# Preparing the dense phase of a hybrid decoder step while the prompt attention drains, with its second normalisation in another order

**Trace summary.** One profiled execution on the slowest core, in us unless ns is written; L12 is line 12 of the kernel. 1 busy time (PEld: TensorE's weight loads), 2 busy tenths in 40 slices (PEclk: granted clock), 3 DMA queues, 4 the chain that ended last, 5 costly groups with the idle time before them and its releaser, 6 DMA issues. The chain is left out here.

```text
span 1809.4 us, 32328 instructions
## 1 busy us (share of the span) xinstructions
PE 1717.5 (95%) x10749; PEld 1530.3 (85%) x10749; DVE 1090.9 (60%) x2482; ACT 956.3 (53%) x1644; POOL 873.9 (48%) x508
## 2 busy tenths in 40 slices
PE   7999999999899999999999968998897999999998
PEld 5888888899788888888888847887886989899897
DVE  6746556331588888887888878885533524324251
ACT  5444444332377888887888768896223312222230
POOL 1614334200257878878778647764341343433332
PEclk9999999999999999999999988999898999999999
DMA  7377684735899999999999876310643657575652
GB/s 234 127 263 241 216 288 153 218 110 135 262 340 345 335 338 359 334 334 357 340 353 327 298 224 159 82 47 28 218 158 139 255 232 277 212 276 217 270 223 108
DMA packets 190955, 426.72 MB, mean 236 GB/s; under 512 B 24201, under 2 KB 85514, under 8 KB 189394
## 3 DMA queue, kind: packets, MB, share of 16 engines
q1 hardware_dynamic: 185330, 414.24, 65.5%
q10 hardware_dynamic: 2304, 8.39, 1.7%
q0 software_dynamic: 3168, 2.11, 0.6%
HBM read 392.36 MB, written 119.59 MB: 283 GB/s over the span
## 5 line engine op out<-in xcount | busy, mean ns | idle before, releaser
L1075 POOL TENSOR_TENSOR vv_lo<-v_raw,vv_hi 128x1024 fp32r<-128x1024 f32 x178 | 400.6, 2257 | 148.7 <-ACT vv_hi L1160 146.7
L1951 POOL TENSOR_TENSOR w_lo<-w_raw,w_hi 128x2048 fp32r<-128x2048 f32 x39 | 180.7, 4634 | 339.3 <-ACT w_hi L1966 339.3
L1152 ACT ACTIVATE kt_hi<-ktp 128x1024 fp32r<-128x1024 f32 (+1 forms) x192 | 186.3, 970 | 107.8 <-PE ktp L1342 107.0
L1179 DVE TENSOR_TENSOR kt_lo<-ktp,kt_hi 128x1024 fp32r<-128x1024 f32 (+1 forms) x192 | 220.9, 1151 | 4.8 <-ACT kt_hi L1152 3.0
L1356 PE MATMUL s_ps<-kt_hi,q_st 128*128 128x256 f32 (+3 forms) x768 | 204.7, 300 | 4.6 <-DVE mx_parts L1232 4.2
L1342 PE MATMUL ktp<-ident,k_raw 128*128 128x128 f32 x1440 | 191.9, 275 | 8.6 <-DVEq L1167 3.8
L1342 PEld LDWEIGHTS ktp<-ident,k_raw 128*128 128x128 f32 x1440 | 167.6, 142 | 35.3 <-DMA k_raw<-in_cache_fox_k 6.7
L705 PE MATMUL acc<-w_hi,xn_hi 128*128 128x512 f32 x480 | 192.2, 400 | 2.4 <-POOL w_lo L338 2.4
L1160 ACT ACTIVATE vv_hi<-v_raw 128x1024 fp32r<-128x1024 f32 (+1 forms) x192 | 191.5, 997 | 4.8 <-PE o_ps L1372 4.3
L1356 PE MATMUL s_ps<-kt_lo,q_st 128*128 128x256 f32 (+3 forms) x768 | 190.0, 281 | 0.0
L705 PE MATMUL acc<-w_lo,xn_hi 128*128 128x512 f32 x480 | 187.5, 391 | 0.0
(11 more groups left out here) (243 smaller groups left out, 4154.2 us busy)
## 6 DMA issues: line engine op xcount, KB each, us to landing
k_raw<-in_cache_fox_k SPq DMA_DIRECT2D x256, 256.0 KB, 6.2
v_raw<-in_cache_fox_v SPq DMA_DIRECT2D x256, 256.0 KB, 5.1
out_win_kv_sample<-in_cache_win_kv SPq DMA_DIRECT2D x32, 2040.0 KB, 9.5
w_raw<-in_w_in SPq DMA_DIRECT2D x32, 1024.0 KB, 5.8
k_raw<-in_cache_win_kv SPq DMA_DIRECT2D x40, 512.0 KB, 10.1
v_raw<-in_cache_win_kv SPq DMA_DIRECT2D x40, 512.0 KB, 10.8
w_raw<-in_w_up SPq DMA_DIRECT2D x16, 1024.0 KB, 5.2
w_raw<-in_w_down SPq DMA_DIRECT2D x16, 1024.0 KB, 5.1
```

The source lines that it names most:

```text
L1075: gp.tensor_tensor(vv_lo[:, slot, 0:tiles, :], v_raw[:, i % RAW_RING, 0:tiles, :], vv_hi[:, slot, 0:tiles, :].bitcast(F32), ALU.subtract). ...
L1152: act.activation(kt_hi[:, slot, :, 0:n], ktp[:, i % 2, :, 0:n], ACT.Copy).then_inc(k_hi, 1)
L1179: ve.tensor_tensor(kt_lo[:, slot, :, 0:n], ktp[:, i % 2, :, 0:n], kt_hi[:, slot, :, 0:n].bitcast(F32), ALU.subtract).then_inc(k_lo, 1)
L1951: gp.tensor_tensor(w_lo[:, slot, :], w_raw[:, slot, :], w_hi[:, slot, :].bitcast(F32), ALU.subtract).then_inc(slab_lo_done, 1)
```

**Timings so far.**

- runs: 1807.36, 1812.62, 1814.37 us
- the profiled execution: 1811.14 us, of which the span from first to last instruction is 1809.4 us
- PE busy: 1717.5 us, 95%
- DVE, ACT, POOL busy: 60%, 53%, 48%
- granted TensorE clock, mean: 0.987 of full speed

**Reference program.**

```
ya = o_fox @ w_branch_a            # 512 x 1024
yb = o_dil @ w_branch_b            # 512 x 1024
mixed = sigmoid(gate_a) * ya + sigmoid(gate_b) * yb
h = x + mixed @ w_out              # 1024 x 1024
u = relu(rmsnorm(h, norm2_g) @ w_up)       # 1024 x 4096
y = h + (u * u) @ w_down           # 4096 x 1024
```

**Modification.** Four edits, all in `attend_prompt` and `finish`; the rest of the program is the same.

1. **Splits moved into the prompt block.** After ACT's last `turns_hi`, a new stage `split_lead` splits slab 0 and the first three of the four head pairs of FOX and of WIN. DVE makes the low part of slab 0 and of the three FOX pairs at its end. The targets lie where the queries and keys of the prompt were: `w0_hi`, `w0_lo` over `qk_raw`, `left_hi`, `left_lo` over `q_hi`, `q_lo` and `k_hi`; the stage waits until all scores are done. For this the biases and masks come first in memory.
2. **The start of `finish`.** ACT and DVE split only the last pair of each kind (DVE first the low part of the three WIN pairs). PE takes output tiles 0 and 1 together: the first three FOX pairs of both at once, then, as the low parts come, the last FOX pair of both, then WIN.
3. **The normalisation's order.** DVE's order is written out; the square root's table is loaded ahead by a square root of the epsilon; slab 9's high part moves from behind the last turn to ahead of tile 3's.
4. **The first `up` products.** Output tiles 0 and 1 start with tokens 0 to 255, which need two split tiles, and go on with tokens 256 to 575 (320 columns).

No DMA is added, removed or moved. `hn`, `sq` and `g2_row` have memory of their own now.

```diff
+LEAD_BEHIND = 25
             gp.tensor_copy(o_all[:, :, SEQ:N_TOK], o_t[:].rearrange("p k q n -> p (k q) n"))   # and .then_inc(sample_kept, 1)
...
+            def split_lead(p, i):
+                if p < PAIRS - 1 or i < CHUNKS - 1:
+                    return
+                act.wait_ge(slab_loaded[0], 32)
+                done(act, scored, at_chunk(p, i))
+                act.activation(w0_hi[:], w_raw[:, 0], ACT.Copy).then_inc(lead_w, 1)
+                act.wait_ge(sample_kept, 1)
+                act.wait_ge(o_copied, 2 + 4 * p)
+                for kind in (FOX, WIN):
+                    part = slice(kind * PAIRS, (kind + 1) * PAIRS - 1)
+                    act.activation(left_hi[:, part, 0:N_TOK], o_all[:, part, :], ACT.Copy).then_inc(lead_hi, 1)
...
+            ve.wait_ge(lead_w, 1)
+            ve.tensor_tensor(w0_lo[:], w_raw[:, 0], w0_hi[:].bitcast(F32), ALU.subtract)
+            part = slice(FOX * PAIRS, (FOX + 1) * PAIRS - 1)
+            ve.wait_ge(lead_hi, 1)
+            ve.tensor_tensor(left_lo[:, part, 0:N_TOK], o_all[:, part, :], left_hi[:, part, 0:N_TOK].bitcast(F32), ALU.subtract)
...
-            slab_part(0, 1, 0)
+            act.sem_inc(slab_hi_done, 1)
             for kind in (FOX, WIN):
-                part = slice(kind * PAIRS, (kind + 1) * PAIRS)
-                act.activation(left_hi[:, part, 0:N_TOK], o_raw[:, part, :], ACT.Copy).then_inc(o_hi_done, 1)
+                act.activation(left_hi[:, (kind + 1) * PAIRS - 1, 0:N_TOK], o_raw[:, (kind + 1) * PAIRS - 1, :], ACT.Copy).then_inc(o_hi_done, 1)
             slab_part(1, 1, 1)
...
+            act.activation(std[:, 0:1], eps_col[:], ACT.Sqrt)
+            mean_square(0)
+            mean_square(1)
+            for t in range(2, TILES):
+                turned_hi(t - 2)
+                mean_square(t)
+            act.wait_ge(acc_done, 10)
+            slab_part(1, 5, 1)
+            for t in range(TILES - 2, TILES):
+                turned_hi(t)
...
+            add(0, 1, 0, 0)
+            add(1, 1, 0, 0)
+            normalise(0)
+            normalise(1)
+            add(2, 1, 0, 0)
+            turned_lo(0)
+            add(3, 1, 0, 0)
+            normalise(2)
+            turned_lo(1)
+            add(4, 1, 0, 0)
+            normalise(3)
+            turned_lo(2)
+            normalise(4)
+            turned_lo(3)
+            turned_lo(4)
...
+            for f in range(2):
+                branch(f, FOX, range(PAIRS - 1))
+            pe.wait_ge(o_lo_done, 1)
+            for f in range(2):
+                branch(f, FOX, range(PAIRS - 1, PAIRS))
+            pe.wait_ge(o_lo_done, 2)
+            for f in range(2):
+                branch(f, WIN, range(PAIRS)).then_inc(branch_done, 1)
...
-                        pe.wait_ge(hn_lo, 2 * 3)
-                        up(0, (0,))
-                        for t in range(TILES - TURN_LATE, TILES):
-                            turn_rows(t)
-                        up(1, (0,))
+                        pe.wait_ge(hn_lo, 2 * 2)
+                        up(0, two_tiles)
+                        turn_rows(3)
+                        pe.wait_ge(h_added, 6)
+                        up(1, two_tiles)
+                        turn_rows(4)
                         pe.wait_ge(hn_lo, 2 * TILES)
```

More of the change, by code:

```diff
@@ L2015, in _ @@
                     b = 2 + 2 * (f % 2)
-                    act.activation(by_half(first[:, f % 2, :]), acc[:, b:b + 2, 0:HALF_TOK], ACT.Relu).then_inc(relu_done, 1)
+                    if g == 0 and f < 2:
+                        act.activation(first[:, f, 0:FIRST_TOK], acc[:, b, 0:FIRST_TOK], ACT.Relu)
+                        act.activation(first[:, f, FIRST_TOK:], acc[:, b + 1, 0:N_TOK - FIRST_TOK], ACT.Relu).then_inc(relu_done, 1)
+                    else:
+                        act.activation(by_half(first[:, f % 2, :]), acc[:, b:b + 2, 0:HALF_TOK], ACT.Relu).then_inc(relu_done, 1)
                     act.wait_ge(u_squared, 8 * g + f + 1)
@@ L2077, in _, with normalise @@
             ve.wait_ge(g2_in, 16)
-            for t in range(TILES):
-                add(t, 1, 0, 0)
+            def normalise(t):
                 ve.wait_ge(std_done, t + 1)
@@ L2107, in _, with branch @@
             pe.sem_inc(relu_done, 2)
-            for f in range(KT):
-                for kind in (FOX, WIN):
[L2110 to L2122, removed]
+            def branch(f, kind, pairs):
+                w_parts = [w[(f // 2) % 2][:].rearrange("p (c k n) -> p c k n", c=2, k=4)[:, kind, :, (f % 2) * P:(f % 2) * P + P] for w in (w_hi, w_lo)]
+                for k in pairs:
+                    for i, (w, x) in enumerate(((w_parts[0], left_hi), (w_parts[1], left_hi), (w_parts[0], left_lo))):
+                        for half in range(HALVES):
+                            last = pe.matmul(acc[:, 4 * (f % 2) + 2 * kind + half, 0:HALF_TOK], w[:, k, :],
+                                             x[:, kind * PAIRS + k, half * HALF_TOK:(half + 1) * HALF_TOK],
+                                             start=(k == 0 and i == 0), stop=(k == 3 and i == 2))
+                return last
@@ new lines, in _ @@
+            for f in range(2):
[6 more added lines that the diff above has]
+                branch(f, WIN, range(PAIRS)).then_inc(branch_done, 1)
+            for f in range(2, KT):
+                if f % 2 == 0:
+                    pe.wait_ge(slab_lo_done, f // 2 + 1)
+                pe.wait_ge(gated, f - 1)
+                for kind in (FOX, WIN):
+                    last = branch(f, kind, range(PAIRS))
@@ L2136, in natural @@
                 pe.wait_ge(slab_lo_done, n + 1)
-                w_parts = [w[:, half, :].rearrange("p (k n) -> p k n", k=4) for w in (w_hi, w_lo)]
+                w_parts = [w[half][:].rearrange("p (k n) -> p k n", k=4) for w in (w_hi, w_lo)]
                 for t in range(TILES):
@@ L2167, in _, with up @@
                 natural(4 + i, i // 2, i % 2, after_mix, turn_behind if i == 3 else None)
-            def up(f, halves):
+            def up(f, parts):
                 slot = (f // 2) % 2
-                w_parts = [w[:, slot, :].rearrange("p (k n) -> p k n", k=KT)[:, :, (f % 2) * P:(f % 2) * P + P] for w in (w_hi, w_lo)]
+                w_parts = [w[slot][:].rearrange("p (k n) -> p k n", k=KT)[:, :, (f % 2) * P:(f % 2) * P + P] for w in (w_hi, w_lo)]
                 for k in range(KT):
                     for i, (w, x) in enumerate(((w_parts[0], left_hi), (w_parts[1], left_hi), (w_parts[0], left_lo))):
-                        for half in halves:
-                            last = pe.matmul(acc[:, 2 + 2 * (f % 2) + half, 0:HALF_TOK], w[:, k, :], x[:, k, half * HALF_TOK:(half + 1) * HALF_TOK],
+                        for half, lo, hi in parts:
+                            last = pe.matmul(acc[:, 2 + 2 * (f % 2) + half, 0:hi - lo], w[:, k, :], x[:, k, lo:hi],
                                              start=(k == 0 and i == 0), stop=(k == KT - 1 and i == 2))
                 return last
+            both_halves = ((0, 0, HALF_TOK), (1, HALF_TOK, N_TOK))
+            two_tiles, other_tiles = ((0, 0, FIRST_TOK),), ((1, FIRST_TOK, N_TOK),)
             for g in range(FF_GROUPS):
```

72 lines of the change are left out of this document (37 added, 35 removed).

**Forecast.** PE was taken as the bound, busy 1717.5 of 1809.4 us, with gains only from removing its pauses. Gains of 8.9 and 13.8 us, together 22.7, gave a forecast of 1789 us, range 1783.5 to 1797.

**Outcome.** The kernel now needs 1.3% less time.

The changed kernel takes 1785.48 us as the median of four runs (1784.54 to 1787.09), the kernel before 1809.99 beside it (1806.93 to 1814.37): a ratio of 0.9871, 95% interval 0.9857 to 0.9885, so 1.3% faster. The forecast was 1789, within 1783.5 to 1797. The profiled span is 1784.6 us against 1809.4.

A forecast was written before the change was run, and what follows sets the result against it.

The forecast's parts named there:

- The sum: Both seams together: 8.9 us at the first plus 13.8 at the second, 22.7 us gained.
- Moved splits, PE's start: Prompt block's end: ACT's pieces take 5.0 us, ending 0.5 ahead of its copy; PE's pause shrinks from 8.37 to 1.7.
- The clock at the first seam: Branch products: with the shorter pause the clock stays at 1.00, 2.7 us gained whole, bounds 0 and 2.7.
- The 1.59 row: Profile row before the change: an unexplained PE wait of 1.59 us that left the clock at 1.00.
- Tile 4's wait: Branch stage: tile 4 waits 0 to 2 us for slab 2 and the gates of tile 2; 0.5 taken.
- The forecast for the branch stage, 51.7: Branch products from 1264.5 to 1316.2: 51.2 us of matmuls plus 0.5 of waiting at tile 4.
- The second seam: First add of last `w_out` columns to end of first `up` products: 67.5 us instead of 81.3, 13.8 gained.
- the table: Normalisation: DVE's work reckoned instruction by instruction, with only 0.7 us of waits between scale 0 and low 3.
- POOL's order: Normalisation: DVE's scale of tile 4 starts 0.5 us ahead of POOL's split of slab 9, so nothing is lost.
- the rival's price: POOL starts first: scale 4 ends 5 us later, possibly losing 2.7 of clock; time 1794 to 1797, chance 0.10.

The follow-up runs named there:

- the second profile of the changed kernel: The changed kernel, unaltered, run once more on one chip with the run that has the loads of x late: 1789.55 us, ratio 0.9895 to the kernel before.
- the two runs that had the queue as it was and no hole: Changed kernel with three more matmuls ending PE's prompt order, 1786.56 us; changed kernel with slab 9's high part ahead of the last mean square, 1789.04 us.
- POOL first: Changed kernel with slab 9's high part ahead of ACT's last mean square, so POOL's low part begins before DVE's scale of tile 4: 1789.04 us.
- the late loads: Changed kernel with SP's loads of x, the sample's x and the gain moved behind the gates of tile 3: 1788.64 us, again 1788.47 us.
- the two with the pause of 1.06 us: Changed kernel with three more matmuls ending PE's prompt order, 1786.56 us; the same plus x, sample's x and gain loaded behind tile 3's gates, 1785.67 us.
- both edits: Changed kernel with x, sample's x and gain loaded behind tile 3's gates and three more matmuls ending PE's prompt order: 1785.67 us, ratio 0.9860 to the kernel before.

**Why the prediction was right, and where it was not.**

- **The sum.** From PE's last prompt matmul to the end of the first `up` products the changed kernel takes 161.8 us and the kernel before 184.5: 22.7, the forecast's sum. Some 1.2 of it is that profile's pace of 0.130: in the runs with tiles 0 and 1 in their old order and without the early table load, whose edits earned nothing, the same stretch takes 163.0 at 0.133, and the saving is 21.5. The spans differ by 2.0 more, because in this profile the prompt ended at 1260.81 and not 1262.83, in code that the change doesn't touch; in the second profile of the changed kernel it ended at 1263.74, and its median was 4.1 us higher. So the difference of the first medians, 24.5, has some luck in it, and that of the second runs, 20.1, some of the other kind.
- **Moved splits, PE's start: right.** ACT's pieces fit with 0.61 us of room (0.5 forecast), PE's pause is 1.70 (1.7).
- **The clock at the first seam: wrong.** The step "I take the 2.7 us as gained whole (the near row is the 1.59 one)" failed. A pause of 1.70 did not keep the clock in six of nine profiles that have it; the hole cost 1.5 us of the 2.7, though with the queue as it was only 0.5 to 0.6 of that reached the end of the branch products. The 1.59 row was a single case, and it stood in other work.
- **Tile 4's wait: right in cause.** The 0.5 taken for the gates was 0.80 and 0.71 in the two runs that had the queue as it was and no hole, and nothing in the profile after, as the hole hid it. So the two terms are not to be added: PE loses the larger one. The forecast for the branch stage, 51.7, was met at 51.75 only because its matmuls came at 0.130 us that time; with 0.133 and the queue as it was the stage takes 52.4 without the hole (two profiles) and 52.9 to 53.0 with it (five), about 1 us more than the forecast.
- **The second seam: right.** The run of 320-column products started 21.7 us after the first add (22.0), and the seam saved 13.9 (13.8), 2.9 of it clock that was lost before; the forecast had this in its difference without naming it. DVE's waits were those of the table: 0.86 us for PE's tile, none after. The early table load cost nothing, and gave nothing.
- **POOL's order: right, the rival's price too high.** The margin was 0.58 us (0.5 forecast). The price of the other order is 2.3 us: I had counted DVE's wait as the whole split and PE's pause with its clock, but by the time that DVE gets there part of the split is over, and a pause of 2.04 kept the clock.

What stays open: what brings the hole in some profiles and not in others. Of the nine with the pause of 1.70 us the three without it are the one with POOL first and both with the late loads; the two with the pause of 1.06 have none. The pause is equally long in the nine, and the late loads are not needed to keep the clock, as the run with POOL first shows. What does separate the nine is when the pause began: in each trace the clock's changes of level keep to one regular beat, and against this beat the pause began within 0.5 us of one place in the six with the hole, and 0.6 to 1.2 us earlier, within 0.1 us of one another, in the three without. The untouched code ahead sets this place, and it differs from run to run. Of the two with the pause of 1.06 us one, that with both edits, began it at the place of the six and had no hole; whether the shorter pause or the loads kept the clock there one run can't tell.

**What to carry to other kernels.**

Where one block drains and the next begins with splits, look for the engines that are idle in the drain, and give them the part of the splits whose inputs are ready; what is gained is the pause of the engine that bounds, and it adds up with savings elsewhere. Before counting such a gain, ask which queue must deliver for the first stage that comes earlier: here the gates, behind 2.9 MB that nobody needed yet. Where two engines shut each other out, write down who starts first and by how much, and put the edit that keeps this order beside the price of the other.

**What the hardware showed that I had not expected.**

A pause of 1.70 us was followed, in six profiles of nine, by a hole of about 3.4 us at 0.50, which began 2.5 to 3.0 us after PE's last matmul, when PE had been busy again for 0.8 to 1.3 us: a stretch of full work at the lower level is not always due to what stands right ahead of it. And the same branch products at a clock of 1.00 came at 0.130 us in one profile and 0.133 in all others, 6.24 and 6.40 us a tile, and the program of the first ran at 0.133 the second time; no run here explains it.
